# Hybrid attention/pooling block on 8 cores: first-stage order of units, raw slots and squares changed

## What was changed

The 12 units of the first stage go two of queries, one of keys and values, and so on. Up to unit 20 the raw weights have seven slots, four of them in `h`, whose own load then waits for these units. Each unit's input comes in the queue just ahead of its weights, and is split just ahead of them. The gain and the first two k-tiles are loaded from ScalarE's queue. ScalarE squares all inputs, from unit 6 on (halo: from unit 3 on), and GpSimd only adds. Units 0 and 1 issue the product of the two high parts first. The norm's matmuls and what follows them move back by one to four units. The warm-up has 4 matmuls, not 5.

```diff
 def _sequence():
-    s = [("q", 0, i) for i in range(Q_UNITS)]
-    s += [("kv", 0, i) for i in range(KV_UNITS)]
+    s = []
+    for i in range(KV_UNITS):
+        s += [("q", 0, 2 * i), ("q", 0, 2 * i + 1), ("kv", 0, i)]
     s += [("q", 1, i) for i in range(Q_UNITS)]
...
 RAW_RING, W_RING = 3, 4
+EARLY_RING = 7
+EARLY = 3 * EARLY_RING
...
-        ahead = 2 if n < AT_KV - 2 else W_RING - 1
+        ahead = W_RING - 1
...
-HALO_AT = [AT_KV - HALO_STEPS + 1 + g for g in range(HALO_STEPS)]
-RSTD_AT = AT_KV + 3
-RSTD_ROW_AT = AT_KV + 6
-K_AT = AT_KV + 12
-Q_AT = (AT_KV + 9, AT_Q1 + 12)
-SCORES_AT = (27, 35, 44, 53)
+HALO_SQUARES_AT = [AT["kv", 0, g] + 1 for g in range(HALO_STEPS)]
+SQUARES_AT = [6 + i for i in range(KT // 2)]
+RSTD_AT = AT_Q1 + 2
+RSTD_ROW_AT = AT_Q1 + 4
+K_AT = AT_Q1 + 11
+Q_AT = (AT_Q1 + 9, AT_Q1 + 14)
+SCORES_AT = (29, 36, 44, 53)
...
+SUM_ORDER = (("own", 1), ("halo", 1), ("own", 2), ("own", 3), ("halo", 2), ("own", 4), ("own", 5), ("own", 6),
+             ("halo", 3), ("own", 7))
...
+FIRST_X_ACT = 2
-WARM_UP = 5
+WARM_UP = 4
...
+            for n in range(FIRST, AT_Q1):                       # sync queue
+                kind, _, i = SEQUENCE[n]
+                if kind == "kv":
+                    sp.dma_start(halo_t[:, ts(i, HALO_STEP), :], x_halo_t[i]).then_inc(halo_in[i], 16)
+                else:
+                    sp.dma_start(xt[:, 2 * i:2 * i + 2, :], x_t[i]).then_inc(x_in[i], 16)
+                load(n)
...
-                if i == 0:                                      # gpsimd
-                    nc.gpsimd.tensor_tensor(sq_sum[:], x2, x2, ALU.mult).then_inc(x_sums, 1)
-                    continue
-
-                pool.wait_ge(x_sums, i)
-                if i < POOL_PAIRS:
-                    nc.gpsimd.tensor_tensor(sq[:], x2, x2, ALU.mult).then_inc(x_sq, 1)
...
-                nc.gpsimd.tensor_tensor(sq_sum[:], sq_sum[:], squared, ALU.add).then_inc(x_sums, 1)
+                if rows == "own":
+                    pool.wait_ge(x_sq_act, i + 1)
+                    first = xt[:, 0:2, :] if i == 1 else sq_sum[:]
+                    nc.gpsimd.tensor_tensor(sq_sum[:], first, xt[:, 2 * i:2 * i + 2, :], ALU.add).then_inc(x_sums, 1)
...
+            act.dma_start(gain_c[:], gain).then_inc(gain_in, 16)
+            for k in range(FIRST_X_ACT):
+                n, half = divmod(k, 2)
+                act.dma_start(xt[:, k, :], x_t[n, :, half, :]).then_inc(x_first[k], 16)
...
                 for m in SPLITS_AT[n]:
                     split(m)                  # now with the unit's input_high / halo_high ahead of it
-                if POOL_PAIRS + 1 <= n <= KT // 2:
-                    squares(n - 1)
+                if n in HALO_SQUARES_AT:
+                    halo_squares(HALO_SQUARES_AT.index(n))
+                if n in SQUARES_AT:
+                    squares(SQUARES_AT.index(n))
...
+                    pe.wait_ge((half_high, w_high)[half], n + 1)     # tensor, units 0 and 1
+                    pe.wait_ge(x_hi, k + 1)
+                    for t in range(TILES):
+                        mm(ps[:, t, :], own(act_h)(k, t), u_h[:, half, :], start=k == 0, stop=False)
                     pe.wait_ge((half_low, w_low)[half], n + 1)
+                    for t in range(TILES):
+                        mm(ps[:, t, :], own(act_h)(k, t), u_l[:, half, :], start=False, stop=False)
                     pe.wait_ge(x_lo, k + 1)
                     for t in range(TILES):
-                        last = parts(ps[:, t, :], own(act_h)(k, t), own(act_l)(k, t), u_h[:, half, :], u_l[:, half, :],
-                                     k == 0, False)
+                        last = mm(ps[:, t, :], own(act_l)(k, t), u_h[:, half, :], start=False, stop=False)
```

More of the change, by code:

```diff
@@ L91 @@
 AT = {u: n for n, u in enumerate(SEQUENCE)}
-AT_KV, AT_Q1, AT_OUT = AT["kv", 0, 0], AT["q", 1, 0], AT["out", 0, 0]
+AT_Q1, AT_OUT = AT["q", 1, 0], AT["out", 0, 0]
 PW_AT = [AT["pw", w, 0] for w in range(2)]
@@ L121, in freed_by, with raw_slot, raw_use, raw_freed_by @@
     return n - LAST_SLOTS + 1
+def raw_slot(n):
+    return n % EARLY_RING if n < EARLY else n % RAW_RING
+def raw_use(n):
+    if n < EARLY:
+        return n // EARLY_RING
+    return EARLY // EARLY_RING + n // RAW_RING - EARLY // RAW_RING
+def raw_freed_by(n):
+    if n < EARLY:
+        return n - EARLY_RING + 1
+    if n < EARLY + RAW_RING:
+        return EARLY - EARLY_RING + raw_slot(n) + 1
+    return n - RAW_RING + 1
 def _split_times():
@@ L152 @@
 POOLED_HIGH_AT = [POOLED_AT[j] if j < 4 else max(POOLED_AT[j], PW_AT[0] + 1) for j in range(U_TILES)]
-X_SUMS = KT // 2 + HALO_STEPS - 1
-POOL_PAIRS = 5
+X_SUMS = KT // 2 - 1 + HALO_STEPS - 1
+SUM_ORDER = (("own", 1), ("halo", 1), ("own", 2), ("own", 3), ("halo", 2), ("own", 4), ("own", 5), ("own", 6),
+             ("halo", 3), ("own", 7))
 H_AT = [UNITS // 4 + 4 * i for i in range(2 * TILES)]
@@ L271, in build @@
         x_in = [sem(f"x_in{i}") for i in range(KT // 2)]
-        raw_in = [sem(f"raw_in{i}") for i in range(RAW_RING)]
+        raw_in = [sem(f"raw_in{i}") for i in range(EARLY_RING)]
         w_high, w_low, unit_done, acc_done = sem("w_high"), sem("w_low"), sem("unit_done"), sem("acc_done")
@@ L276, in build @@
         half_high, half_low, x_hi, x_lo = sem("half_high"), sem("half_low"), sem("x_hi"), sem("x_lo")
-        x_sq, x_sums, x_ms, rstd_ready, rope_scaled = (
-            sem("x_sq"), sem("x_sums"), sem("x_ms"), sem("rstd_ready"), sem("rope_scaled"))
+        x_sums, x_ms, rstd_ready, rope_scaled = sem("x_sums"), sem("x_ms"), sem("rstd_ready"), sem("rope_scaled")
         x_sq_act, rstd_wide, rstd_tp, rstd_ev = sem("x_sq_act"), sem("rstd_wide"), sem("rstd_tp"), sem("rstd_ev")
@@ L308, in heads, with raw_buf @@
             return ap.rearrange("p (h d) -> p h d", h=n)
+        early_raw = h[:].rearrange("p t (s c) -> p (t s) c", c=UNIT)
+        def raw_buf(n):
+            i = raw_slot(n)
+            return raw[:, i, :] if i < RAW_RING else early_raw[:, i - RAW_RING, :]
         def split_slot(n, base, extra):
@@ L346, in load @@
             def load(n):
[L347 to L367, removed]
+                if n >= EARLY_RING:
+                    sp.wait_ge(w_low, raw_freed_by(n))
+                sp.dma_start(raw_buf(n), weights[n]).then_inc(raw_in[raw_slot(n)], 16)
+            for n in range(FIRST):
+                for half in range(2):
+                    k, cols = 2 * n + half, ts(half, BANK)
+                    sp.dma_start(raw_buf(n)[:, cols], weights[n, :, cols]).then_inc(w_first[k], 16)
+                    if k >= FIRST_X_ACT:
+                        sp.dma_start(xt[:, k, :], x_t[n, :, half, :]).then_inc(x_first[k], 16)
+            for n in range(FIRST, AT_Q1):
[5 more added lines that the diff above has]
+                load(n)
             consts = [(ident[:], ident_c), (rope[:], rope_c), (mask[:], mask_c), (pscale[:], pool_scale)]
@@ L371, in _ @@
                        for a in range(2)]
-            for n in range(KT // 2, UNITS):
+            for dst, src in consts:
+                sp.dma_start(dst, src).then_inc(const_in, 16)
+            for n in range(AT_Q1, UNITS):
                 load(n)
-                if n - KT // 2 < len(consts):
-                    dst, src = consts[n - KT // 2]
-                    sp.dma_start(dst, src).then_inc(const_in, 16)
                 if n in H_AT:
                     t, half = divmod(H_AT.index(n), 2)
+                    if t == 0 and half == 0:
+                        sp.wait_ge(w_low, EARLY)
                     cols = ts(half, D // 2)
@@ L397, in _ @@
             nc.gpsimd.memset(ones[:], 1.0).then_inc(zeroed, 1)
[L399 to L403, removed]
-                else:
-                    pool.wait_ge(x_in[i], 16)
-                if i == 0:
-                    nc.gpsimd.tensor_tensor(sq_sum[:], x2, x2, ALU.mult).then_inc(x_sums, 1)
-                    continue
-                pool.wait_ge(x_sums, i)
-                if i < POOL_PAIRS:
-                    nc.gpsimd.tensor_tensor(sq[:], x2, x2, ALU.mult).then_inc(x_sq, 1)
[L413 to L417, removed]
-                nc.gpsimd.tensor_tensor(sq_sum[:], sq_sum[:], squared, ALU.add).then_inc(x_sums, 1)
[L419 to L427, removed]
+            for done, (rows, i) in enumerate(SUM_ORDER):
+                if done:
+                    pool.wait_ge(x_sums, done)
+                if rows == "own":
+                    pool.wait_ge(x_sq_act, i + 1)
+                    first = xt[:, 0:2, :] if i == 1 else sq_sum[:]
+                    nc.gpsimd.tensor_tensor(sq_sum[:], first, xt[:, 2 * i:2 * i + 2, :], ALU.add).then_inc(x_sums, 1)
+                else:
+                    pool.wait_ge(halo_sq, i + 1)
+                    first = halo_t[:, 0:HALO_STEP, :] if i == 1 else halo_sum[:]
+                    nc.gpsimd.tensor_tensor(halo_sum[:], first, halo_t[:, ts(i, HALO_STEP), :], ALU.add
+                                            ).then_inc(x_sums, 1)
```

(48 more changed lines are left out.)

## What the kernel has to compute

```python
h_n  = rms_norm(h, norm_gain)                # h: 16 meta tokens + 2048 tokens, 2048 wide
proj = h_n @ w_in                            # q 1024 | k 128 | v 128 | g_attn 1024 | u 1024 | g_pool 1024
a = swa_sink_attention(rope(q), rope(k), v, sinks)   # chunks of 64, window of 2 chunks + meta + sink
p = multiscale_pool(u, pool_w, pool_scale)   # trailing means of 2, 4, 8, 16
h = h + concat[a * silu(g_attn), p * silu(g_pool)] @ w_out
out = rms_norm(h, final_norm_gain)[meta dropped]
```

## The kernel as it stood

| | |
|---|---|
| time, median of 3 runs (range) | 349.28 us (348.3 to 350.5) |
| profiled execution, span of its slowest core | 347.0 us (the eight cores: 344.5 to 347.0) |
| TensorE matmul busy | 329.7 us (95%) |
| VectorE / ScalarE / GpSimd busy | 230.5 / 183.6 / 66.9 us |
| chain that ended last | TensorE 89% of the span |
| 0 to 8 us: TensorE busy (4.64 of it warm-up), GB/s | 6.24 us, 145 |
| 8 to 12 us: TensorE, VectorE, GpSimd busy, GB/s | 3.23, 2.88, 1.65 us, 325 |
| 16 to 20 us: the same | 2.00, 4.00, 3.78 us, 255 |
| 20 to 24 us: the same | 2.15, 4.00, 1.53 us, 206 |
| 28 to 32 us: the same | 4.00, 1.80, 0.00 us, 251 |
| 70 to 345 us: TensorE busy, of 275 us | 268.16 us |

### Its profile

How to read it: one execution, slowest core, us unless ns; L and a number is a source line. 1 busy time by engine, 2 the same in 40 slices (tenths; PEclk the granted TensorE clock), 3 DMA queues, 4 the chain that set the end, 5 groups by cost and what they waited for, 6 DMA issues and landing times.

```text
span 346.7 us, 5621 instructions; the slowest of 8 cores (344.5 to 347.0 us)
## 1 busy us (share of the span) xinstructions
PE 329.7 (95%) x2227; PEld 305.0 (88%) x2227; DVE 230.5 (66%) x315; ACT 183.6 (53%) x328; POOL 66.9 (19%) x64
## 2 busy tenths in 40 slices
PE   6589999999999999999999999999999999999990
PEld 4368999889999999999999999999988888888890
DVE  3897794996956775765575877876866474555312
ACT  4755882846543655554645466765454464444212
POOL 2650477000000300222064512000000020020300
PEclk9969999999999999999999999999999999999997
DMA  6959646358475593463336433756777857655044
GB/s 166 313 169 316 209 152 192 99 174 275 157 242 176 146 276 127 144 207 138 118 129 181 129 116 133 232 163 213 238 228 213 229 175 244 227 150 170 0 121 121
DMA packets 19770, 62.46 MB, mean 180 GB/s; under 512 B 2720, under 2 KB 3488, under 8 KB 19616
## 3 DMA queue, kind: packets, MB, share of 16 engines
q1 hardware_dynamic: 19744, 62.10, 57.4%
HBM read 60.00 MB, written 2.10 MB: 179 GB/s over the span
## 4 chain that ended last, share of the span: by engine, by line
PE 89%; issue 3%; DVE 2%; DMA 2%; SPq 1%; ACT 1%; ACTq 0%; POOLq 0%; POOL 0%; DVEq 0%
PE ps L1043 28%; PE ps L1044 27%; PE ps L1045 27%; DMA raw<-in_weights 2%; DVE act_l L745 1%; PE ps L1175 1%; PE ps L1186 1%; PE ps L1188 1%; PE ps L1174 1%; PE ps L1149 1%; DVE wl L740 1%; PE ps L1208 1%; DVE wl L946 0%; SPq L357 0%; SPq L356 0%
## 5 line engine op out<-in xcount | busy, mean ns | idle before, releaser
L740 DVE TENSOR_TENSOR wl<-raw,wh 128x1024 fp32r<-128x1024 f32 x84 | 109.8, 1311 | 57.4 <-ACT wh L488 57.1
L488 ACT ACTIVATE wh<-raw 128x1024 fp32r<-128x1024 f32 (+1 forms) x88 | 90.7, 1040 | 81.0 <-PE ps L1045 42.0
L1043 PE MATMUL ps<-act_h,wl 128*128 128x256 f32 (+1 forms) x384 | 110.1, 287 | 0.0
L1045 PE MATMUL ps<-act_l,wh 128*128 128x256 f32 (+1 forms) x384 | 109.3, 285 | 0.0
L1044 PE MATMUL ps<-act_h,wh 128*128 128x256 f32 (+1 forms) x384 | 109.3, 285 | 0.0
L1043 PEld LDWEIGHTS ps<-act_h,wl 128*128 128x128 f32 x384 | 73.3, 191 | 0.2
L1044 PEld LDWEIGHTS ps<-act_h,wh 128*128 128x128 f32 x384 | 73.3, 191 | 0.0
L1045 PEld LDWEIGHTS ps<-act_l,wh 128*128 128x128 f32 x384 | 73.2, 191 | 0.0
L1043 PE MATMUL ps<-wh,act_l 128*128 128x512 f32 (+1 forms) x112 | 40.4, 361 | 7.3 <-DVE act_l L745 4.3
L1044 PE MATMUL ps<-wh,act_h 128*128 128x512 f32 (+1 forms) x112 | 39.6, 354 | 0.0
L1045 PE MATMUL ps<-wl,act_h 128*128 128x512 f32 (+1 forms) x112 | 39.5, 353 | 0.0
(11 more groups left out here) (145 smaller groups left out, 492.6 us busy)
## 6 DMA issues: line engine op xcount, KB each, us to landing
raw<-in_weights SPq DMA_DIRECT2D x100, 512.0 KB, 4.3
h<-in_x_own SPq DMA_DIRECT2D x4, 512.0 KB, 6.4
out<-h SPq DMA_DIRECT2D x8, 256.0 KB, 3.9
xt<-in_x_t SPq DMA_DIRECT2D x6, 256.0 KB, 6.6
raw<-in_weights SPq DMA_DIRECT2D x4, 256.0 KB, 4.7
halo_t<-in_x_halo_t SPq DMA_DIRECT2D x4, 256.0 KB, 5.6
fg<-in_fgain SPq DMA_DIRECT2D x1, 1024.0 KB, 8.1
xt<-in_x_t SPq DMA_DIRECT2D x4, 128.0 KB, 5.2
```

Source lines behind the costliest of these rows:

```text
L488: return nc.scalar.activation(dst, src, ACT.Copy, scale=scale)
L740: tt(split_slot(n, wl, xw_l), raw[:, n % RAW_RING, :], split_slot(n, wh, xw_h).bitcast(F32), ALU.subtract).then_inc(w_low, 1)
L1043: mm(out_ap, x_l, y_h, start=first, stop=False)
L1045: return mm(out_ap, x_h, y_l, start=False, stop=last)
```

## On the chip

The kernel now needs 1.6% less time.

The changed kernel takes 343.79 us, median of 4 runs (343.64 to 344.65), beside 349.21 us (348.3 to 350.5) for the kernel before: a ratio of 0.9836, 95% interval 0.9812 to 0.9861, 5.4 us less. The span of the profiled execution is 342.8 us, where it was 347.0 us.

What follows compares the result with a forecast made beforehand. TensorE bounds the kernel, except in its first 24 us, where it idles about 8.2 us. The opening gains 8.3 us, less 1.3 us discount: 349.3 - 7.0 = 342.3 us, 8 in 10 between 339.0 and 346.0.

Steps and rivals of the forecast that it cites:

- this cause: Opening: GpSimd's work slows VectorE's input splits, making most of TensorE's about 8.2 us idle; without it, splits run short.
- more TensorE work per byte: First-stage order: two query units and one key/value unit give TensorE 9.6 us of work for 7.2 us of delivery.
- the delivery of the first three units: Opening: at 319 GB/s a unit with input takes 2.4 us; first key/value unit done near 17.5 us, before 25.8.
- The gap of 2 us: Opening, after units 0 and 1 are done near 11.5 us: TensorE waits about 2 us.
- The discount: Taken off the 8.3 us gain: 1.3 us, for a possible clock drop at the gap and GpSimd's ten sums slowing VectorE.
- its largest term: Opening: work done near 17.5 us that before was done at 25.8 us, a gain of 8.3 us.
- The feared way to slower: Around 40 to 75 us: norm, rotation, scores and ScalarE's squares starve weight splits by 9 us; 351 us, slower chance 0.04.

## Afterwards

### Why the prediction was right in its direction and short in one term

**The main cause of the 5.4 us is that GpSimd no longer works beside VectorE's splits in the opening.** Before, three input splits took 4.09 us beside GpSimd's squares and sums, TensorE of every core waited 3.0 to 3.2 us for VectorE's split of the third unit's weights, and on the slowest core it idled about 8.2 us in all between 6.39 and 22.84 us. After, GpSimd is still until 35.7 us, a pair of splits takes 0.88 us, and TensorE has no gap over 0.5 us from its first real matmul to the norm on any core. With GpSimd's squares of five pairs and their sums put back, everything else as changed, the kernel took 350.02 us, 1.0013 (0.9992 to 1.0033) of the kernel before, against 0.9836 for the change: all of the gain was gone. The forecast named this cause, and that step held.

**It is not enough alone.** Moving only the squares to ScalarE gave 0.9981 (0.9963 to 0.9999): the opening got 3 us shorter, but GpSimd's sums then fell beside the halo splits, which took 3.0 to 3.2 us for four tiles instead of 1.14 us, and beside the weight splits, 2.3 us instead of 1.23, and the 3 us were gone by the end of the key/value units. With the changed hours of GpSimd but the old order, slots and loads, 3.7 us were won by 50.7 us and lost at the norm, where TensorE waited 1.3 to 4.0 us for GpSimd's last sum and on five cores then ran at half clock; 1.0040 (1.0017 to 1.0064). What the new order gives is a place for the sums: three of the four groups of halo inputs are split while GpSimd is silent, their squares are ready early, and the sums end in time. With the old order alone put back, GpSimd idled 10.72 us at its second sum and ended at 62.7 us instead of 57.9. How much time the old order alone costs at the higher clock no run shows, nor what the three slots alone cost there. The forecast credited the order with more TensorE work per byte. That was not seen to matter: with the old order alone put back no core had a gap over 0.8 us in the first stage, on the chip of the lower clock.

GpSimd's and TensorE's timelines of the changed kernel show how close it is:

```profile
35.70 1.82 POOL L436 TENSOR_TENSOR sq_sum<-xt 128x512 f32<-128x512 f32 x1 [34.57 <-ACT xt L549]
37.60 1.29 POOL L440 TENSOR_TENSOR halo_sum<-halo_t 128x512 f32<-128x512 f32 x1
...
55.78 2.15 POOL L436 TENSOR_TENSOR sq_sum<-sq_sum,xt 128x512 f32<-128x512 f32 x1
```

```profile
58.73 0.95 PE L1141 MATMUL ps<-ones,halo_sum 128*128 128x2 f32 x8
...
60.43 0.49 PE L1063 MATMUL ps<-wh,act_l 128*128 128x512 f32 x1
```

The last sum ends at 57.9 us and TensorE reaches the norm at 58.7 us, 0.8 us later.

**The step that missed: the delivery of the first three units.** The forecast had the first real matmul near 5 us, units 0 and 1 done at 11.5 us, and the first key/value unit done at 17.5 us, 8.3 us ahead. On the slowest core it was done at 21.2 us, 3.7 us later than forecast and 4.6 us ahead of the 25.8 us of before. Most of the miss, 2.5 us, is when unit 2 is there, the third unit and the first of keys and values. To be done at 17.5 us, with 4.1 us of matmuls, it had to be split by 13.4 us, and as ScalarE and VectorE take 2.3 us for that, its weights had to reach ScalarE by about 11 us; they reached it at 13.6 us and were split at 15.9 us. Another 1.0 us is that TensorE, started late, was busy with units 0 and 1 until 16.9 us, and 0.2 us that the unit took 4.3 us and not 4.1. The kernel before had shown the delivery already: its eight cores took up the weights of unit 2 at 12.8 to 14.2 us, and the changed kernel's at 11.8 to 14.1. The 319 GB/s of the steady opening do not hold from the start, as the first 8 us ran at 145 GB/s. The row of the kernel before:

```profile
12.83 1.06 ACT L488 ACTIVATE wh<-raw 128x1024 fp32r<-128x1024 f32 x1 [0.87 <-DMA raw<-in_weights]
```

**The late start was a miss that cost nothing in the end.** The first real matmul came at 6.8 to 8.9 us, not near 5, since the first input, now on ScalarE's queue, landed about 7 us after its issue. The Trainium skill, page "DMA: Bandwidth & Descriptors", section "Issuing engines are not separate DMA queues", says that transfers of all issuing engines interleave on the same 16 DMA engines, and that a second issuing engine saves issue time only. The traces agree: with these loads back on the sync queue the first matmul came at 6.25 us on the slowest core, but the weights of unit 2 were there at 13.8 us, and at 13.6 us in the changed kernel. Only the small first inputs differ: they landed 4.9 us after their issue on the sync queue, and 7.2 us on ScalarE's. TensorE then waited 3.44 us and went on at half clock, and on a chip of the higher clock the cores at equal clock ended no sooner (spans of 341.6 us in the mean beside 340.5 us for the changed kernel). The gap of 2 us that the forecast put ahead of unit 2 is filled in the changed kernel by units 0 and 1, started late and run at half rate.

**The discount covered part of the miss by luck.** Of 8.3 us, 1.3 us were taken off for a lower clock at the gap and for GpSimd's sums. There was no gap at unit 2 and no fall of the clock there, and the sums held up nothing: the slow matmuls, seven to fourteen on each core, were at the very start and are part of the late start above. With the measured time of the first key/value unit and no discount, the sum is 8.3 - 3.7 = 4.6 us, beside 4.2 us by the two profiled spans and 5.4 us by the medians. So the total, 1.5 us above the forecast, came nearer than its largest term, which missed by 3.7 us.

**The feared way to slower did not come.** The forecast's rival was that norm, rotation and scores, pressed together, starve the weight splits after 40 us. The slowest core has one wait of TensorE from 35 us on, 0.6 us long, and it is not for a weight split. The one kernel that was slower than before, with order, slots and loads put back, did lose its time at the norm, but by GpSimd's late sum.

### What to carry to other kernels

Ask of an engine with slack not only whether it is off the chain of waits, but beside whose work its instructions fall: here GpSimd's work made VectorE's instructions take 1.9 to 3.6 times as long, and moving it without looking where it lands gave 0.2%. Give such work a window with both ends checked, after what it would slow and before who waits for its end. An earlier first matmul was worth nothing here, where the third unit's delivery is what TensorE meets next: it turned a late start into a wait of 3.44 us and a clock of 0.50 behind it. And before a steady rate is used for the first units, look in the trace of the kernel before when they were taken up.

### What the runs showed of the hardware

- VectorE's split of 128x1024 took 1.23 us alone and 2.3 us beside GpSimd's sums; four halo splits took 1.14 us alone, 3.0 to 3.2 us beside its sums and 4.10 us beside its squares and sums. The Trainium skill, page "GPSIMD Engine Reference", section "Key points", says that GpSimd shares its SBUF interfaces with VectorE, with contention for VectorE's instructions with two SBUF inputs. Each of these splits has two, and the traces agree.
- TensorE's clock fell after a wait in several kernels: to 0.50 after 3.44 us (first inputs on the sync queue), to 0.61 and 0.50 after 4.03 us (at the norm, with order, slots and loads put back), and to 0.50 after 4.5 us (GpSimd's squares put back). In the changed kernel the matmuls from 8.9 to 14.1 us start 0.43 us apart, as at the lower level of 1.2 GHz, while the granted clock of 8 to 12 us reads 1.00; with the old order, on the chip of the lower clock, it reads 0.50 in that window:

```profile
8.00:12.00 4.00, 3.04 (x7) 2.48 (x8) 3.11 (x7) 3.69 (x9) 0.00 (x0) 0.50 1.02 302
...
24.00:28.00 4.00, 4.00 (x17) 3.29 (x16) 3.36 (x6) 3.54 (x8) 0.00 (x0) 0.81 0.98 347
```

- The second of these rows, from the same core, has 0.81 in the window of 24 to 28 us, though TensorE is busy throughout. On that chip the cores' mean clock was about 0.88, and the kernel before took 375.4 us, beside 349.2 to 349.9 us on the others. What sets this was not tried.
